# A two-layer decoder trunk: the conditioning sums move from VectorE to GpSimd, and the loads around them are re-ordered

## The chip, the cores and the metric

The kernel runs on one core of one Trainium2 chip. The metric is the device time of one execution in microseconds (us); lower is better. The engines named here are TensorE (PE in the profile), VectorE (DVE), ScalarE (ACT), GpSimd (POOL) and the queue of SyncE (SP), from which most transfers are issued.

## What is computed

One sequence of 512 tokens of width 1024 goes through two equal layers, all in 32-bit floats. In short:

```python
c_act = silu(c)
for l in range(2):
    mod = c_act @ ada_w[l] + ada_b[l]            # 1024 -> 6144: six rows of 1024
    sh1, sc1, g1, sh2, sc2, g2 = split(mod, 6)
    h = rms_norm(x, norm_mix_w[l]) * (1 + sc1) + sh1
    aq, ak, av, mqk, mv, mi, mf, mo, ga, gb = split_cols(h @ w_in[l])
    ya = sliding_window_attention(rope(norm(aq)), rope(norm(ak)), av) @ w_attn_up[l]
    mq, mk = silu(causal_depthwise_conv(mqk))     # width 4
    yb = (sigmoid(mo) * norm(mlstm(mq, mk, mv, mi, mf))) @ w_mlstm_up[l]
    x = x + g1 * ((sigmoid(ga) * ya + sigmoid(gb) * yb) @ w_out[l])
    h2 = rms_norm(x, norm_ffn_w[l]) * (1 + sc2) + sh2
    x = x + g2 * grouped_moe(h2)                  # 16 experts, 2 for each token
```

The change concerns the first line in the loop. `mod` is a vector times a 1024 x 6144 matrix: 24 MB of weights are read once per layer, for few operations on each.

## The kernel before

`ada_w` is cut into twelve pieces of 512 columns for each layer. A piece is 1024 x 512 floats, 2 MB, and lies in SBUF as 128 partitions x 8 rows k x 512 columns. Its product with the conditioning vector is made in two steps. `sum_ada` (L1396 to L1404, VectorE) forms, in each partition, the sum over k of the piece's row k times the column `cz[:, k]`: one TENSOR_SCALAR (L1401) and seven SCALAR_TENSOR_TENSOR (L1403), each 128x512. `mod_sum` (L955 to L963, TensorE) then adds over the 128 partitions with a matrix of ones, and `mod_chunk` (L1377 to L1395, VectorE) puts the result where it is used.

The first four pieces of layer 0 are worked off in a head by TensorE. The rest is the list `STREAM`: during layer l, pieces 4 to 11 of that layer (numbers n = 0 to 7, "own") and then pieces 0 to 3 of the last layer (n = 8 to 11, "next"). `ADA_AT` says behind which product on TensorE each `mod_sum` stands.

A layer's mixer part is written out as one order of TensorE's products (`group_order`), which share two PSUM banks in turn; `take` waits until the bank is free again, and `through(eng, name, i)` lets another engine wait until a product is done. The stages are: q and kv for four token tiles; the gates; then sixteen steps s, of which s = 0 to 7 are `mqk`, 8 to 11 `mv`, 12 to 15 `mo`. Beside the products the steps hold, on VectorE, the convolution `conv` (L1457, L1459) and its silu (L1465), and one attention unit each for s = 4 to 11: `att_max` (L1475 to L1480), exponentials on ScalarE, `att_norm` (L1488 to L1491), with TensorE's scores before and its transposes and outputs behind (L1037, L1049, L1060). `gate_rows` (L1508 to L1534) follows at s = 12. In the kernel before, `sum_ada` runs at the end of each even step s >= 2 on VectorE. Behind the sixteen steps come the transposes of the gate rows (`rT`, L1090), then eight steps with `ga` and `ya`, then eight with `gb` and `yb` (the second merge loop), then `wo`, the norm, the router, and the experts with their streamed weights.

GpSimd does little: the powers -1/2 of the norms (L570, L576), eight additions of 128x512 in the second merge loop (L590), and DMA issues (L593 to L596, L612, L630). It takes everything in order.

All pieces of `ada_w` go through one buffer, `ada_w8`, which is the token tile `xs` (x is kept in DRAM meanwhile, and comes back with `x_back`). The own sums are left in row 0 of that buffer. So a piece is loaded in two transfers: rows 1 to 7 as soon as the sum before is done, row 0 when TensorE has read that sum (L422 to L426). The other weights go through six slots of `weight_ring` (`SLOT`): q 3, kv 4, mqk0 5, mqk1 0, mv 1, mo 2, ga0 3, ga1 0, ya 1, yb 2, gb0 3, gb1 0, wo0 4, wo1 5. SP's queue issues these loads in order, each behind its wait.

Of the kernel before, what the change touches and what calls it, by code (L numbers as in the profile page):

```python
# [26 lines left out]
P = 128  # L27
# [49 lines left out]
def trunk(nc, x, c, positions, ada_w, ada_b, norm_mix_w, norm_ffn_w, w_in, b_igate, b_fgate,  # L77
# [30 lines left out]
    with ExitStack() as ctx:  # L108
# [63 lines left out]
        ada_w8 = as8(xs[:, :, :].rearrange("p i d -> p (i d)"))  # L172
        mrow = regU[:, 0:1024].rearrange("p (b n) -> p b n", b=2)

        def sum_buf(n):

            return ada_w8[:, 0, :] if n < N_OWN else regP[:, 512 * (n % 2):512 * (n % 2) + 512]
# [84 lines left out]
        ada_in = lsem("ada_in")  # L262
# [3 lines left out]
        pj_ready, mid_ready = lsem("pj_ready"), lsem("mid_ready")  # L266
# [84 lines left out]

        def start_layer(eng, l):

            wait_reg(eng, mix_cleared, l + 1)
# [10 lines left out]
        def _(sp):  # L365
# [41 lines left out]
            for name in ("q", "kv", "mqk0"):  # L407
                load(0, name)
            sp.wait_ge(head_sum, HEAD_ADA)
            for name in ("mqk1", "mv", "mo"):  # L410
                load(0, name)
            sp.sem_inc(mix_cleared, 1)

            with sp.Fori(0, DEPTH) as l:
                nxt = nc.s_assert_within(l + 1, 1, DEPTH - 1, skip_runtime_bounds_check_because="used where l < DEPTH - 1 only")

                def load_ada(n):
# [3 lines left out]
                    if n:  # L421
                        sp.wait_ge(mid_ready, n)  # L422
                    sp.dma_start(ada_w8[:, 1:KD, :], src[:, 1:KD, :]).then_inc(ada_in, 16)
                    if 1 <= n <= N_OWN:
                        through(sp, "ada", n - 1)
                    sp.dma_start(ada_w8[:, 0:1, :], src[:, 0:1, :]).then_inc(ada_in, 16)  # L426
# [4 lines left out]
                sp.dma_start(xsave.rearrange("(i p) d -> p i d", p=P), xs[:, :, :]).then_inc(x_kept, 16)  # L431
                wait_reg(sp, x_kept, l * 16 + 16)
# [6 lines left out]
                load(l, "ga0")  # L439
# [16 lines left out]
                load_ada(7)  # L456
# [17 lines left out]
                through(sp, "ya", 7)  # L474
                load_gate(0, 0)
# [3 lines left out]
                load_ada(9)  # L479
                load_ada(10)  # L480
# [800 lines left out]
        def _(dve):  # L1281
# [79 lines left out]
            with dve.Fori(0, DEPTH) as l:  # L1361
# [249 lines left out]
                for j in range(8):  # L1611
# [12 lines left out]
                    if j == 0:  # L1624
                        sum_ada(7)
# [213 lines left out]
```

## Time and profile before

| | us |
|---|---|
| median of 3 runs (1797.78 to 1802.51) | 1800.51 |
| the profiled execution | 1801.19 |
| its span in the trace | 1799.6 |
| PE busy | 1515.8 (84%) |
| DVE busy | 634.9 (35%) |
| ACT busy | 324.7 (18%) |
| POOL busy | 123.7 (7%) |

The span holds two layers. In layer 0 the mixer part reaches from about 50 to 560 us and the experts from there to about 890; in layer 1 from about 920 to 1430, and on to the end. In the timelines a row is: start, duration, engine, line, operation, output<-input, shape, count, and in brackets the engine's idle time before it with what ended it. An engine's row with a count above one is a run of such instructions.

### The profile page before, as it was taken

The page shows a single profiled execution, that of the slowest core. Times are in us where ns is not written, and L with a number is a line of the kernel's source. Part 1 is how long each engine was busy: PE and PEld are TensorE (multiplying, and loading weights), DVE is VectorE, ACT ScalarE, POOL GpSimd, SP SyncE. Part 2 cuts the span into 40 slices and gives each one's busy share as a digit, 9 for nine tenths or more (in the row PEclk, how much of TensorE's full clock was granted, in tenths as well). Part 3 has the DMA queues.
Part 4 walks back from the last instruction along what each step waited for, and adds up shares of the span by engine and source line. Part 5 has one row for each costly group of instructions (what it writes and reads, how often), then busy time and mean ns, then how long its engine had stood idle before and what let it go on. Part 6 is the DMA issues. An engine that isn't in the chain of part 4 may idle for free.

```text
span 1799.6 us, 18362 instructions
## 1 busy us (share of the span) xinstructions
PE 1515.8 (84%) x5723; PEld 681.1 (38%) x5724; DVE 634.9 (35%) x1581; ACT 324.7 (18%) x825; POOL 123.7 (7%) x157
## 2 busy tenths in 40 slices
PE   3898889998993799988549889899899739899994
PEld 1544434544442233333225344445444313333331
DVE  1356663334324122211134766343333321112222
ACT  3233311110001112211132233112000111111220
POOL 1000000001102000000021000000011010000001
PEclk9899989999997899999869999899999969999997
DMA  9942343125436599999871133320634369997994
GB/s 323 352 176 101 134 140 140 47 94 194 150 124 223 174 340 376 383 379 375 313 274 47 65 122 141 140 94 3 231 140 187 114 218 375 378 371 245 309 362 164
DMA packets 167467, 383.35 MB, mean 213 GB/s; under 512 B 12944, under 2 KB 15216, under 8 KB 167408
## 3 DMA queue, kind: packets, MB, share of 16 engines
q1 hardware_dynamic: 134224, 273.04, 43.0%
q0 software_dynamic: 21664, 83.89, 12.2%
q10 hardware_dynamic: 11520, 25.70, 4.7%
q8 instruction: 29, 0.48, 0.1%
q14 instruction: 30, 0.25, 0.0%
HBM read 346.95 MB, written 35.65 MB: 213 GB/s over the span
## 4 chain that ended last, share of the span: by engine, by line
PE 63%; DVE 11%; DMA 10%; issue 6%; SPq 5%; ACT 3%; POOL 1%; POOLq 0%; DVEq 0%; ACTq 0%
PE bank L993 21%; PE bank L1215 15%; PE bank L982 9%; PE bank L1227 6%; DMA weight_ring<-in_w_up_dram 5%; PE bank L1163 5%; DVE x_tokens L1403 4%; SPq L464 2%; DMA regA<-in_w_up_dram 2%; PE bank L1207 1%; DMA expert_rows<-merged_features 1%; SPq L467 1%; DVE weight_ring L1459 1%; PE bank L916 1%; ACT weight_ring L737 1%
## 5 line engine op out<-in xcount | busy, mean ns | idle before, releaser
L993 PE MATMUL bank<-h_features,weight_ring 128*128 128x512 f32 x768 | 350.0, 610 | 1.9 <-ACT regB L727 1.3
L1215 PE MATMUL bank<-weight_ring,merged_features 128*64 128x512 f32 x960 | 228.7, 632 | 32.4 <-DMA weight_ring<-in_w_up_dram 25.3
L993 PEld LDWEIGHTS bank<-h_features,weight_ring 128*128 128x128 f32 x768 | 148.7, 196 | 188.3 <-issue 188.0
L982 PE MATMUL bank<-weight_ring,h_features 128*128 128x512 f32 (+1 forms) x512 | 210.0, 570 | 6.4 <-ACT h_features L675 6.2
L1777 DVE TENSOR_TENSOR merged_features<-bank,merged_features 64x512 f32<-64x512 f32 x44 | 30.5, 693 | 381.1 <-ACT merged_features L861 381.1
L982 PEld LDWEIGHTS bank<-weight_ring,h_features 128*128 128x128 f32 x512 | 101.3, 201 | 102.7 <-issue 93.1
L1215 PEld LDWEIGHTS bank<-weight_ring,merged_features 128*64 128x64 f32 x960 | 74.4, 145 | 163.1 <-issue 158.5
L1215 PE MATMUL bank<-h_features,merged_features 128*64 128x512 f32 x256 | 117.3, 613 | 11.8 <-DMA regA<-in_w_up_dram 10.8
L1227 PE MATMUL bank<-weight_ring,merged_features 128*64 128x512 f32 x528 | 120.6, 598 | 1.6 <-DVE merged_features L1764 1.6
L1215 PE MATMUL bank<-regA,merged_features 128*64 128x512 f32 x256 | 117.7, 615 | 0.0
L1163 PE MATMUL bank<-weight_ring,merged_features 128*128 128x512 f32 x256 | 113.8, 608 | 3.0 <-POOL merged_features L590 3.0
L861 ACT ACTIVATE merged_features<-bank 64x512 f32<-64x512 f32 x46 | 27.1, 589 | 367.6 <-PE bank L1215 367.6
L1403 DVE SCALAR_TENSOR_TENSOR x_tokens<-x_tokens,c_padded 128x512 f32<-128x512 f32 x112 | 84.2, 752 | 4.0
L1163 PEld LDWEIGHTS bank<-weight_ring,merged_features 128*128 128x128 f32 x256 | 49.7, 195 | 65.6 <-issue 62.5
L852 ACT ACTIVATE merged_features<-bank,mod_cols,scale 128x64 f32<-128x64 f32 x192 | 61.9, 403 | 63.1 <-PE bank L1207 60.8
L1207 PE MATMUL bank<-ident,merged_features 64*128 64x64 f32 x384 | 34.9, 233 | 42.9 <-DMA merged_features<-expert_rows 42.9
L1764 DVE TENSOR_TENSOR merged_features<-bank,g_rows 128x512 f32<-128x512 f32 x46 | 31.8, 691 | 91.1 <-PE bank L1227 83.0
L1760 DVE TENSOR_SCALAR merged_features<-bank,scale,mod_cols 128x64 f32<-128x64 f32 x192 | 52.8, 337 | 31.3 <-PE bank L1207 29.8
L1215 PEld LDWEIGHTS bank<-h_features,merged_features 128*64 128x64 f32 x256 | 34.8, 141 | 74.4 <-issue 74.4
L993 PE MATMUL bank<-regB,weight_ring 128*128 128x512 f32 x128 | 57.4, 594 | 1.6 <-DVE regB L1630 1.6
L1207 PEld LDWEIGHTS bank<-ident,merged_features 64*128 64x128 f32 x384 | 28.2, 142 | 80.4 <-DMA merged_features<-expert_rows 43.1
L1227 PEld LDWEIGHTS bank<-weight_ring,merged_features 128*64 128x64 f32 x528 | 35.4, 136 | 60.1 <-issue 58.0
(313 smaller groups left out, 1425.4 us busy)
## 6 DMA issues: line engine op xcount, KB each, us to landing
weight_ring<-in_w_gate_dram SPq DMA_DIRECT2D x22, 2048.0 KB, 15.5
weight_ring<-in_w_up_dram SPq DMA_DIRECT2D x22, 2048.0 KB, 24.5
weight_ring<-in_w_down_dram POOLq DMA_DIRECT2D x22, 2048.0 KB, 13.8
x_tokens<-in_ada_w_dram SPq DMA_DIRECT2D x24, 1792.0 KB, 7.3
weight_ring<-in_w_in_dram SPq DMA_DIRECT2D x18, 2048.0 KB, 15.1
h_features<-in_w_gate_dram SPq DMA_DIRECT2D x10, 2048.0 KB, 17.6
regA<-in_w_up_dram SPq DMA_DIRECT2D x10, 2048.0 KB, 28.0
regB<-in_w_down_dram POOLq DMA_DIRECT2D x10, 1536.0 KB, 11.6
```

The source lines that it names most:

```text
L464: sp.dma_start(gate_w[p], of(w_gate, l, e)).then_inc(w_gu[p], 16)
L852: last = ac.activation(xT[:, k, :], ps[2][:, MB * k:MB * k + MB], ACT.Identity, scale=A2[:, k:k + 1], bias=modc[:, 24 + k:25 + k])
L982: ins = te.matmul(bank[:, 0:w], hT[:, k, P * i:P * i + P], wv[:, k, :], start=(k == 0), stop=(k == KD - 1))
L993: ins = te.matmul(bank[:, :], wv[:, k, c0:c0 + P], rhs[:, k, :], start=(k == 0), stop=(k == kn - 1))
L1163: ins = te.matmul(bank[:, :], merged[:, k, P * i:P * i + P], slot(f"wo{k // 4}", 4, D)[:, k % 4, 512 * h:512 * h + 512], start=(k == 0), s ...
L1207: ins = te.transpose(ps[(2, 6)[k % 2]][:, MB * k:MB * k + MB], xg[p][:, P * k:P * k + P], ident[MB * p:MB * p + MB, MB * p:MB * p + MB])
L1215: ins = te.matmul(ps[3][64 * part:64 * part + 64, :], xT[:, k, :], w[:, k, :], start=(k == 0), stop=(k == KD - 1))
L1227: ins = te.matmul(ps[5][64 * half:64 * half + 64, :], hxT[:, k, :], down_w[p][k][:, 512 * half:512 * half + 512], start=(k == 0), stop=(k ...
L1403: link(ve.scalar_tensor_tensor(acc, ada_w8[:, k, :], cz[:, k, 0:1], acc, ALU.mult, ALU.add))
L1760: last = ve.tensor_scalar(xT[:, k, :], ps[6][:, MB * k:MB * k + MB], A2[:, k:k + 1], modc[:, 24 + k:25 + k], ALU.mult, ALU.add)
L1764: ve.tensor_tensor(yb, ps[5][:, :], g2bc[:, :], ALU.mult).then_inc(y_taken, 1)
L1777: ve.tensor_tensor(hx, ps[3][64:P, :], hsil[64:P, :], ALU.mult).then_inc(hx_ready, 1)
```

## The change

The eight own sums of each layer move to GpSimd: one multiplication of the whole piece, 128 x 8 x 512, by the columns of `cz`, in place, and three additions that halve the rows (4 x 512, 2 x 512, 512 elements in each partition), each behind a wait for the one before. The four next sums stay on VectorE, now at steps j = 0, 1, 2, 3 of the second merge loop and no longer at 0, 2, 4, 6. A piece is loaded in one transfer, into one of four places (`ADA_SLOT`: `x` is the token tile, 3 and 0 are ring slots 3 and 0, `A` is `regA`). `ADA_AT` is shifted with it: the own pieces are read by TensorE behind mqk 4 and 6, mv 0 and 2, mo 0 and 2, ya 0 and 1, the next ones behind yb 1 to 4. On SP's queue ga0 and ga1 move behind the pieces that use their slots; mqk0, mqk1, mv and mo are loaded for both layers after the tokens of the layer are normalised and no longer during the experts of the layer before; and the small parameters of the next layer come after the weights of expert 2.

```diff
-ADA_AT = {("mqk", 3): 0, ("mqk", 5): 1, ("mqk", 7): 2, ("mv", 1): 3, ("mv", 3): 4, ("mo", 1): 5, ("mo", 3): 6,
-          ("ya", 1): 7, ("yb", 1): 8, ("yb", 3): 9, ("yb", 5): 10, ("yb", 7): 11}
+ADA_AT = {("mqk", 4): 0, ("mqk", 6): 1, ("mv", 0): 2, ("mv", 2): 3, ("mo", 0): 4, ("mo", 2): 5,
+          ("ya", 0): 6, ("ya", 1): 7, ("yb", 1): 8, ("yb", 2): 9, ("yb", 3): 10, ("yb", 4): 11}
+ADA_SLOT = ("x", 3, "x", 3, "x", 3, 0, "x", "x", "A", "x", "A")
...
+        def ada_there(eng, n):
+            eng.wait_ge(ada_in[ADA_SLOT[n]], 16 * ADA_SLOT[:n + 1].count(ADA_SLOT[n]))
+        def summed(eng, n):
+            if n < N_OWN:
+                eng.wait_ge(own_sums, n + 1)
+            else:
+                eng.wait_ge(next_sums, n - N_OWN + 1)
...
-            for name in ("q", "kv", "mqk0"):
-                load(0, name)
-            sp.wait_ge(head_sum, HEAD_ADA)
-            for name in ("mqk1", "mv", "mo"):
+            for name in ("q", "kv"):
                 load(0, name)
...
                 sp.dma_start(xsave.rearrange("(i p) d -> p i d", p=P), xs[:, :, :]).then_inc(x_kept, 16)
+                sp.wait_ge(head_sum, HEAD_ADA)
+                for name in ("mqk0", "mqk1", "mv", "mo"):
+                    load(l, name)
                 wait_reg(sp, x_kept, l * 16 + 16)
                 load_ada(0)
...
                 through(sp, "q", NT - 1)
-                load(l, "ga0")
+                load_ada(1)
...
-                load_ada(1)
+                through(sp, "ada", 0)
                 load_ada(2)
+                through(sp, "ada", 1)
+                load_ada(3)
                 through(sp, "mqk", 7)
-                load(l, "ga1")
-                load_ada(3)
+                load_ada(6)
+                through(sp, "ada", 2)
                 load_ada(4)
+                through(sp, "ada", 3)
+                load_ada(5)
                 through(sp, "mv", NT - 1)
                 load(l, "ya")
-                load_ada(5)
-                load_ada(6)
+                through(sp, "ada", 4)
+                load_ada(7)
+                through(sp, "ada", 5)
+                load(l, "ga0")
                 through(sp, "mo", NT - 1)
                 load(l, "yb")
-                load_ada(7)
+                through(sp, "ada", 6)
+                load(l, "ga1")
+                through(sp, "ada", 7)
                 load_ada(8)
...
+                def sum_ada(n):      # on GpSimd
+                    ada_there(pool, n)
+                    w = ada_home[ADA_SLOT[n]]
+                    po.tensor_tensor(w, w, cz[:, :, 0].unsqueeze(2).to_broadcast([P, KD, 512]), ALU.mult).then_inc(sum_step, 1)
+                    for t, half in enumerate((4, 2, 1)):
+                        pool.wait_ge(sum_step, 3 * n + t + 1)
+                        ins = po.tensor_tensor(w[:, 0:half, :], w[:, 0:half, :], w[:, half:2 * half, :], ALU.add)
+                        if half > 1:
+                            ins.then_inc(sum_step, 1)
+                    ins.then_inc(own_sums, 1)
...
                 for i in range(NT):
                     power(1 + i, rsq[:, 0:10], ssq[:, 0:10])
+                for n in range(N_OWN):
+                    sum_ada(n)
...
                     if s == 7:
                         dve.wait_ge(rows_zeroed, 16)
                         ve.memset(vaug[:, :, :, DM:DM + 1], 1.0)
-                    if s % 2 == 0 and s >= 2:
-                        sum_ada(s // 2 - 1)
-                mod_chunk(ADA_AT["mo", NT - 1])
...
-                    if j == 0:
-                        sum_ada(7)
...
-                    if j % 2 == 0:
-                        sum_ada(N_OWN + j // 2)
+                    if j < len(STREAM) - N_OWN:
+                        sum_ada(N_OWN + j)
```

## Rows read from the trace of the kernel before

**Rows 1.** The page: busy time by engine.

```profile
PE 1515.8 (84%) x5723; PEld 681.1 (38%) x5724; DVE 634.9 (35%) x1581; ACT 324.7 (18%) x825; POOL 123.7 (7%) x157
```

**Rows 2.** Waits of PE, 100 to 300 us: us in total, times, longest.

```profile
PE bank L916 <- DVEq L1404: 13.7, 4, 7.4
PE bank L960 <- DVEq L1404: 5.6, 2, 4.9
```

**Rows 3.** Lines L1401 and L1403: ns min/median/max, first and last start.

```profile
L1401 DVE TENSOR_SCALAR x_tokens<-x_tokens,c_padded x16: 476/481/487, 130.3 to 1173.5; 128x512 f32<-128x512 f32 x16
L1403 DVE SCALAR_TENSOR_TENSOR x_tokens<-x_tokens,c_padded x112: 750/752/754, 130.9 to 1178.7; 128x512 f32<-128x512 f32 x112
```

**Rows 4.** Timeline of PE, layer 0, columns as explained above.

```profile
110.27 7.13 PE L993 MATMUL bank<-h_features,weight_ring 128*128 128x512 f32 x16
...
257.86 1.87 PE L916 MATMUL bank<-ones,x_tokens 128*128 128x1 f32 x8 [7.38 <-DVEq L1404]
259.59 16.53 PE L982 MATMUL bank<-weight_ring,h_features 128*128 128x512 f32 x32
...
276.89 0.63 PE L1090 MATMUL bank<-ident,regA 128*128 128x128 f32 x4
```

**Rows 5.** POOL's groups by form: busy us, mean ns, idle before.

```profile
L590 POOL TENSOR_TENSOR merged_features<-merged_features,regU 128x512 f32<-128x512 f32 x16 | 20.2, 1263 | 169.1 <-DVEq L1638 169.1
L561 POOL MEMSET block_thresholds<- 128x1 f32 x7 | 0.3, 88 | 0.0
```

**Rows 6.** Timeline of POOL in layer 0.

```profile
102.41 1.95 POOL L570 TENSOR_TENSOR rstd_qk<-sum_sq_qk,minus_half 128x10 f32<-128x10 f32 x1 [8.37 <-DVEq L1374]
...
412.23 1.27 POOL L590 TENSOR_TENSOR merged_features<-merged_features,regU 128x512 f32<-128x512 f32 x1 [17.15 <-DVEq L1638]
...
444.93 1.26 POOL L590 TENSOR_TENSOR merged_features<-merged_features,regU 128x512 f32<-128x512 f32 x1 [9.04 <-DVEq L1638]
```

**Rows 7.** Timeline of DVE in the second merge loop.

```profile
412.23 1.54 DVE L1401 TENSOR_SCALAR regP<-x_tokens,c_padded 128x512 f32<-128x512 f32 x1 [0.25 <-DVE regU L1636]
...
433.70 0.69 DVE L1636 SCALAR_TENSOR_TENSOR regU<-regU,bank 128x512 f32<-128x512 f32 x1 [12.24 <-PE bank L993]
...
444.95 0.16 DVE L1382 COPY next_mod_cols<-bank 128x4 f32<-128x4 f32 x1 [0.26 <-PE bank L916]
```

**Rows 8.** Timelines of DVE and POOL between the layers.

```profile
916.76 1.29 DVE L1790 SCALAR_TENSOR_TENSOR x_tokens<-regA,gate_weights,x_tokens 128x1024 f32<-128x1024 f32 x1 [0.35 <-DMA regA<-expert_rows,slot_index]
...
916.65 0.56 POOL L576 TENSOR_TENSOR rstd<-sum_sq,minus_half 128x1 f32<-128x1 f32 x1 [1.50 <-DVEq L1338]
```

**Rows 9.** Timeline of DVE: q and k of the last token tile.

```profile
104.39 0.82 DVE L1427 TENSOR_TENSOR regA<-regA,rstd_qk 128x640 f32<-128x640 f32 x1 [2.12 <-POOL rstd_qk L570]
...
107.60 0.20 DVE L1442 COPY regA<-regA 128x64 f32<-128x64 f32 x1
```

**Rows 10.** Timeline of DVE: step s = 7, and `gate_rows`.

```profile
169.54 0.55 DVE L1457 TENSOR_SCALAR weight_ring<-regU,param_cols 128x512 f32<-128x512 f32 x1 [1.03 <-ACT regU L713]
170.12 2.33 DVE L1459 SCALAR_TENSOR_TENSOR weight_ring<-regU,param_cols,weight_ring 128x512 f32<-128x512 f32 x3
...
177.60 0.16 DVE L1488 TENSOR_TENSOR att_small<-att_small 128x4 f32<-128x4 f32 x1 [2.29 <-ACT att_small L739]
...
178.01 1.14 DVE L1491 TENSOR_SCALAR weight_ring<-weight_ring,att_small 128x256 f32<-128x256 f32 x4
...
242.39 0.67 DVE L1508 SCALAR_TENSOR_TENSOR merged_features<-merged_features 4x512 f32<-4x512 f32 x1
...
251.44 0.15 DVE L1534 TENSOR_TENSOR gate_small<-gate_small 4x4 f32<-4x4 f32 x1
```

**Rows 11.** DMA issues: count, KB each, median us to landing.

```profile
x_tokens<-in_ada_w_dram SPq DMA_DIRECT2D x24, 1792.0 KB, 7.3
```

**Rows 12.** The chain of work that ended last: start us, us, what.

```profile
884.53 0.70 DVE merged_features L1764
...
973.67 7.06 PE bank L993 x16
...
1771.70 0.70 DVE merged_features L1764
...
1794.40 1.29 DVE x_tokens L1790
```

**Rows 13.** Timeline of SP's queue.

```profile
561.14 1.64 SPq L464 DMA_DIRECT2D h_features<-in_w_gate_dram  x1
...
924.08 0.58 SPq L431 DMA_DIRECT2D x_kept<-x_tokens  x1
```

More of the change, by code:

```diff
@@ L171, in trunk @@
         head_w = [as8(ring[:, 0, :]), as8(ring[:, 1, :]), as8(ring[:, 2, :]), hT[:, :, :]]
-        ada_w8 = as8(xs[:, :, :].rearrange("p i d -> p (i d)"))
+        ada_home = {"x": as8(xs[:, :, :].rearrange("p i d -> p (i d)")), "A": as8(regA[:, :]), 0: as8(ring[:, 0, :]), 3: as8(ring[:, 3, :])}
         mrow = regU[:, 0:1024].rearrange("p (b n) -> p b n", b=2)
         def sum_buf(n):
-            return ada_w8[:, 0, :] if n < N_OWN else regP[:, 512 * (n % 2):512 * (n % 2) + 512]
+            return ada_home[ADA_SLOT[n]][:, 0, :] if n < N_OWN else regP[:, 512 * (n % 2):512 * (n % 2) + 512]
         ident = sb("ident", [P, P])
@@ L261, in trunk @@
         x_kept = gsem("x_kept_out")
-        ada_in = lsem("ada_in")
+        ada_in = {at: lsem(f"ada_in_{at}") for at in ada_home}
+        sum_step, own_sums, next_sums = lsem("sum_step"), lsem("own_sums"), lsem("next_sums")
         xg_in, y_out = [esem("xg_in0"), esem("xg_in1")], esem("y_out")
@@ L265, in trunk @@
         h1_ready, h1_low, h1_high = (lsem(n) for n in ("h1_ready", "h1_low", "h1_high"))
-        pj_ready, mid_ready = lsem("pj_ready"), lsem("mid_ready")
+        pj_ready = lsem("pj_ready")
         pj_free = [lsem("pj_free0"), lsem("pj_free1")]
@@ L420, in load_ada @@
                     src = cols8(ada_w, DEPTH - 1 if ahead else l, 512 * c_, 512)
[L421 to L426, printed above, removed]
+                    sp.dma_start(ada_home[ADA_SLOT[n]], src).then_inc(ada_in[ADA_SLOT[n]], 16)
                 wait_reg(sp, head_xn, l * NT + NT)
@@ L474, in _ @@
                 through(sp, "ya", 7)
+                load_ada(9)
                 load_gate(0, 0)
@@ L478, in _ @@
                 load(l, "wo1")
-                load_ada(9)
+                summed(sp, 8)
                 load_ada(10)
+                summed(sp, 9)
+                load_ada(11)
                 through(sp, "gb", 3)
                 load_gate(1, 1)
-                load_ada(11)
-                sp.wait_ge(mid_ready, len(STREAM))
+                summed(sp, 10)
                 sp.dma_start(xs[:, :, :], xsave.rearrange("(i p) d -> p i d", p=P)).then_inc(x_back, 16)
@@ L489, in _ @@
                 load_up(1, 1)
-                with sp.If(l < DEPTH - 1):
-                    sp.wait_ge(x_upd, NT)
-                    params(nxt)
                 sp.wait_ge(pj_ready, GI[("rl", 0)] + 1)
@@ L496, in _ @@
                 load_up(2, 2)
+                with sp.If(l < DEPTH - 1):
+                    sp.wait_ge(x_upd, NT)
+                    params(nxt)
                 wait_reg(sp, mix_done, l * 4 + 4)
@@ L510, in _ @@
                     load(nxt, "kv")
-                    wait_reg(sp, y_ready, blocks_through(sp, E - 2))
-                    load(nxt, "mqk0")
                     wait_reg(sp, gu_ready, blocks_through(sp, E - 1))
-                    load(nxt, "mqk1")
-                    load(nxt, "mv")
                     wait_reg(sp, y_ready, blocks_through(sp, E - 1))
-                    load(nxt, "mo")
                 with sp.If(l == DEPTH - 1):
@@ L955, in mod_sum @@
                 def mod_sum(n):
-                    pe.wait_ge(mid_ready, n + 1)
+                    summed(pe, n)
                     bank = take("ada", n)
@@ L1397, in sum_ada @@
                 def sum_ada(n):
-                    dve.wait_ge(ada_in, 32 * n + 32)
-                    acc = sum_buf(n)
-                    link(ve.tensor_scalar(acc, ada_w8[:, 0, :], cz[:, 0, 0:1], None, ALU.mult))
+                    ada_there(dve, n)
+                    acc, w = sum_buf(n), ada_home[ADA_SLOT[n]]
+                    link(ve.tensor_scalar(acc, w[:, 0, :], cz[:, 0, 0:1], None, ALU.mult))
                     for k in range(1, KD):
-                        link(ve.scalar_tensor_tensor(acc, ada_w8[:, k, :], cz[:, k, 0:1], acc, ALU.mult, ALU.add))
-                    ve.sem_inc(mid_ready, 1)
+                        link(ve.scalar_tensor_tensor(acc, w[:, k, :], cz[:, k, 0:1], acc, ALU.mult, ALU.add))
+                    ve.sem_inc(next_sums, 1)
                 ve.memset(conv_u[:, :, 0:3], 0.0)
```

## The prediction, on record before the changed kernel ran

> **What bounds the kernel now.** I read the page first: PE is busy for 84% of the span and POOL for 7% [rows 1], so only two things matter: what makes PE wait, and what the idle POOL would cost if it were used. The waits of PE between 100 and 300 us come next, because all own sums lie there. PE waits for the end of a sum (L1404) six times in layer 0, 13.7 + 5.6 = 19.3 us together, the longest 7.4 us [rows 2]. Then the timeline of PE: behind such a wait its products run slower. The 32 matmuls behind the longest wait take 16.53 us, where undisturbed ones take 7.13 us for 16 [rows 4], so 2.3 us are lost; four more groups of the stage lose less each, and I put all five at 7 us, an estimate. So the stage, which ends where the gate rows are transposed (276.9 us [rows 4]), would end at 276.9 - 19.3 - 7 = 250.6 us if no sum were ever waited for. That is the most that the change can take from this stage: 26 us in each layer. The reason for the waits is a full VectorE: a sum is 0.48 + 7 x 0.75 = 5.7 us of work, 6 us with its gaps [rows 3], in a step whose products take some 8 us.
>
> **Part 1, the sums leave VectorE.** Eight times 6 us of DVE work go in each layer, and with them, by themselves, the 26 us above. What replaces them must be priced on POOL.
>
> **Part 2, a sum on POOL.** It works through 4096 + 2048 + 1024 + 512 = 7680 elements in each partition. The nearest row is the 128x512 addition, 1263 ns [rows 5]. Taken in proportion this is 2.47 ns an element and 18.9 us for a piece. If the smallest POOL instruction, 88 ns [rows 5], is taken off as fixed cost, it is 2.29 ns and 18.0 us. I take 18.5: about 9.9 us for the multiplication, then 4.9, 2.5 and 1.3. Eight pieces are 148 us. POOL is free from 104.4 us (its last power of q and k ends then [rows 6]); TensorE reads the last own piece behind ya 1, at about 285 us even if nothing waits. So POOL by itself can keep up: each piece would be ready 5 to 20 us before it is asked for, and the speed of POOL alone costs nothing. A piece that was loaded behind the reading of the one before it lands 7.3 us (for 1792 KB [rows 11]) to 8 us after its issue, which is in that count.
>
> **Part 3, what a long POOL instruction does to VectorE.** This decides. In the second merge loop POOL's addition and VectorE's L1401 start together, and the rows are plain: POOL runs from 412.23 to 413.50 [rows 6], and the DVE instruction, which takes 0.48 us elsewhere in all 16 cases [rows 3], takes 1.54 us and ends 0.27 us after POOL's [rows 7]. It was held for the whole of POOL's instruction. All eight sums of that loop begin so. A DVE instruction that reads PSUM isn't held: the copy at 444.95 takes 0.16 us, although POOL adds from 444.93 to 446.19 [rows 6, 7]. So I take every DVE instruction with all operands in SBUF to be held while POOL computes, and those with a PSUM operand not. By this trace a hold lasts at most 1.26 us; with the change it lasts up to 9.9 us.
> The Trainium skill, page "SBUF — State Buffer", section "Who interferes with whom", says the same: DVE and GpSimd share one port pair, an exclusive lock for the whole instruction, which DVE needs in its 2-port modes and, against a GpSimd instruction that reads SBUF, with two SBUF inputs. On the held TENSOR_SCALAR the trace agrees (1.54 against 0.48 us); on two SBUF inputs no row decides, and [rows 8] shows one beside a tiny POOL instruction that isn't held.
>
> Which DVE work of the sixteen steps is of that kind? In a step with a convolution: L1457, three of L1459, the silu, and of the attention unit two small ones, one small addition and a run of four L1491, so ten groups if a run of instructions with no wait between them counts as one [rows 10]. Between two POOL instructions of one piece there is a wait; one such DVE group gets through, and POOL has the port again. So while POOL works on a piece (18.5 us, 20.5 with the groups let through), VectorE does four groups, about 40% of one step, instead of more than two steps.
>
> **The walk through layer 0**, with these rules (times are mine, starts from the rows):
> - Pieces 0 and 1 run from 104.4 us. VectorE has just begun with q and k of the last tile, 11 instructions from 104.39 to 107.8 us [rows 9], all in SBUF. One group for each POOL instruction gives their end at about 141.5 us. The `gsum` bank is freed behind them, so TensorE stops in front of the first transposes of q, at 117.4 us (the mqk 1 product ends then [rows 4]), and goes on at 142: +24.5 us.
> - Piece 2 lands 8 us after TensorE has read piece 0, piece 3 behind piece 1. Both fall on steps with a convolution, ten groups each: the convolution is held four times, and then the scores wait for `att_max`. Each piece adds 18 to 19 us: together +37.
> - Pieces 4 and 5 fall on mv and mo, where only the attention unit is held (multiplication, then the 4.9 and 2.5 us additions, in part beside products): +11 and +8.
> - Pieces 6 and 7 run into `gate_rows`, 24 instructions in SBUF from 242.39 to 251.6 us before [rows 10]. Four groups for each piece; the rest follows. The transposes of the gate rows wait for it: +25 for both.
> Sum: 24.5 + 37 + 19 + 25 = 106 us above the 250.6, so the stage ends at about 357 and not at 276.9: +80 us in each layer. Layer 1 has the same pattern (the same product starts at 973.67 [rows 12]), so 160 us.
>
> **Part 4, the second merge loop.** Four sums of 6 us at steps 0 to 3. VectorE waited 12.24 us for PE at step 2 [rows 7], and the pieces are loaded one step ahead; each sum is begun beside a POOL addition as before. x comes back earlier. I count nothing; if that cover were gone, a late sum would cost what it does before, up to 7 us.
>
> **Part 5, loads.** mqk0 to mo leave the experts' end. There the last rows are stored and gathered: from the last but one y row to the last addition layer 0 takes from 884.53 to 918.05, 33.5 us [rows 8, 12], and layer 1, where no such loads run, 1771.70 to 1795.7, 24.0 us [rows 12]. I count -9 us (0 to -9.5). In their new place they follow the store of x, 924.08 us in layer 1 [rows 13]; 8 MB in front of the first piece, mqk0 is needed at 973.67 [rows 12]: hidden by some 35 us. The parameters that now follow the weights of expert 2 don't hold a weight: the gate load goes out at 561.14 [rows 13] and waits for the router in any case; nothing (0 to -2). ga0 waits until piece 5 was read and lands 8 us later, well before the late gate rows are done; nothing.
>
> **Sum.** 1801.2 + 160 - 9 = 1952; the profiled execution lies 0.7 us above the median, so I predict 1951 us.
>
> **Rivals.**
> A. Only DVE instructions like the one seen held (TENSOR_SCALAR and COPY, SBUF to SBUF) are held; those with two SBUF inputs run on, as [rows 8] might mean. Then of q and k only the last two copies wait (+6 with the first convolutions), a piece holds L1457, the runs of L1491 and one small one, about 9 us for each of pieces 2 to 6 (+45), and `gate_rows` with its three TENSOR_SCALAR +12. 63 - 26 = 37 us a layer: 1801 + 74 - 9 = 1866. The same follows about if VectorE, once it has the port, keeps it through a chain.
> B. Faster: a long POOL instruction lets VectorE in between its elements, so that a hold stays at the 1.3 us seen. Its place is the multiplication; its price is under 1.3 us for each hold, hidden beside products. It decides if the holds of a step stay below about 3 us together, which is what a step gains when 6 us of sums leave every second one. Then both layers win 26 us, and the tail 9: 1801 - 52 - 9 = 1740. For it speaks only that no longer POOL instruction is in the trace.
> C. POOL takes the port again at once and nothing gets through in a piece. Four groups, some 3 us, more for each piece: 1951 + 2 x 8 x 3 = 1999.
> D. The sums do not do what they say, or POOL's broadcast operand is cheap: at half the price of an element (9 us a piece) the holds halve: 1801 + 2 x (53 - 26) - 9 = 1846.
>
> **Chances.** Forecast 0.45, A 0.25, C 0.12, D 0.07, B 0.11. The range has to take in A and C, and the bounds of the POOL price (18.0 to 18.9 us a piece, +-6 us): 1855 to 2010. Left out are B and most of D. What a measurement can tell from no change is 0.3%, 5.4 us. Faster 0.11, the same 0.02, slower 0.87.
>
> **What would show it.** L1427, L1457, L1459 and L1508 with maxima of 5 to 10 us instead of 0.8, 0.55, 0.75 and 0.7 us; POOL busy for some 148 us more a layer; PE's longest waits on VectorE between 104 and 360 us, with `gates` of the first transposes at 142 us; the gate rows' transposes at about 357 us. The prediction is wrong if L1459 keeps its 0.75 us (then A), if no DVE instruction is longer than 3 us (then B), or if a POOL multiplication takes far from 9.9 us.

## The result and the profile after

| | before | changed |
|---|---|---|
| median, 4 runs each | 1801.51 us (1797.78 to 1804.59) | 1907.08 us (1897.62 to 1909.16) |
| ratio to before | | 1.0577 (1.0535 to 1.0618) |
| the profiled execution / its span | 1801.19 / 1799.6 us | 1908.01 / 1906.4 us |

The change makes the kernel slower by 105.6 us, 5.8%. The prediction was 1951 us, with a range of 1855 to 2010 us. One of the four runs of `short_instructions` took 3196.73 us, for a reason that isn't known, and stands in none of the numbers below.

Line numbers behind about L170 are larger in the changed kernel; L1485, L1487 and L1493 are the convolution and its silu (before: L1457, L1459, L1465), L1503 to L1519 the attention unit, L1118 the transposes of the gate rows (L1090), L600 and L603 the new GpSimd sums.

The page of the changed kernel, busy time by engine, against [rows 1]:

```profile
PE 1533.8 (80%) x5723; PEld 691.6 (36%) x5724; DVE 718.3 (38%) x1453; ACT 324.4 (17%) x825; POOL 372.0 (20%) x221
```

DVE has 128 instructions fewer, the sixteen sums of 8, and is recorded as busy for 83 us more: the length of a record contains the time in which the instruction is held (experiment 3 has the same instructions without it). POOL gained 248 us for 16 pieces, 15.5 us for a piece.

Cut into stages by rows that both kernels have (the end of the last power of q and k, the transposes of the gate rows, the first gate and up product, the last but one y row), the difference lies in one place:

| stage | before | changed |
|---|---|---|
| start to the last power of q and k, layer 0 | 104.4 | 92.1 |
| to the gate rows' transposes, layer 0 | 172.5 | 235.5 |
| to the first expert product | 318.2 | 318.1 |
| to the last but one y row | 289.5 | 287.3 |
| to the last power of q and k, layer 1 | 91.2 | 85.5 |
| to the gate rows' transposes, layer 1 | 174.8 | 234.6 |
| to the first expert product | 317.6 | 317.3 |
| to the end | 331.5 | 336.0 |

The two stages of sixteen steps cost 123 us more together, the new places of the loads give back 12 us at the start and 6 us between the layers, and the experts differ by a few us either way. The last stage is longer by 4.5 us here, but it scatters: with the same loads it took 329.7 us in experiment 4 and 337.9 us in experiment 8.

POOL in the timeline of the changed kernel, layer 0 (columns as in front):

```profile
92.05 7.03 POOL L600 TENSOR_TENSOR x_tokens<-x_tokens,c_padded 128x4096 f32<-128x4096 f32 x1
99.16 9.05 POOL L603 TENSOR_TENSOR x_tokens<-x_tokens 128x2048 f32<-128x2048 f32 x3
108.17 7.03 POOL L600 TENSOR_TENSOR weight_ring<-weight_ring,c_padded 128x4096 f32<-128x4096 f32 x1
115.28 8.31 POOL L603 TENSOR_TENSOR weight_ring<-weight_ring 128x2048 f32<-128x2048 f32 x3
167.77 7.24 POOL L600 TENSOR_TENSOR x_tokens<-x_tokens,c_padded 128x4096 f32<-128x4096 f32 x1 [44.18 <-DMA x_tokens<-in_ada_w_dram]
```

And DVE beside it, the last tile of q and k, which took 3.4 us before [rows 9]:

```profile
99.80 4.87 DVE L1456 TENSOR_TENSOR regA<-regA,qk_norm_rows 128x512 f32<-128x512 f32 x1
104.59 2.42 DVE L1457 TENSOR_TENSOR regA<-regA,qk_norm_rows 128x128 f32<-128x128 f32 x1
107.05 1.26 DVE L1462 TENSOR_TENSOR regP<-regA,cos 128x80 f32<-128x80 f32 x1
108.23 7.07 DVE L1463 TENSOR_TENSOR regP<-regA,sin 128x80 f32<-128x80 f32 x1
115.22 0.23 DVE L1464 TENSOR_TENSOR regP<-regA,cos 128x80 f32<-128x80 f32 x1
115.38 4.53 DVE L1465 TENSOR_TENSOR regP<-regA,sin 128x80 f32<-128x80 f32 x1
```

Lay the two fences side by side. L1463, 80 elements in each partition, takes 7.07 us and ends 0.1 us behind the multiplication that began at 108.17; its neighbour L1464, of the same size, takes 0.23 us. The four short ones in a row take 1.26, 7.07, 0.23 and 4.53 us: here each boundary between two GpSimd instructions lets one or two through.

The waits of PE, 100 to 360 us, against [rows 2] (us in total, times, longest):

```profile
PE bank L1077 <- DVE regP L1528: 21.6, 3, 14.8
PE bank L1046 <- DVEq L1476: 19.8, 1, 19.8
PE bank L1065 <- DVEq L1506: 19.6, 2, 10.3
PE bank L1010 <- DVEq L1420: 4.7, 1, 4.7
```

None of them is for a sum: the 19.3 us of waits for L1404 are gone, and in their place PE waits for what VectorE does late, the freeing of a bank (L1476), the maxima of the scores (L1506), the copy of the transposed attention probabilities (L1528). PE's granted clock over the stage fell with it, from 0.94 to 0.80. The first row is the kernel before, the second the changed one:

```profile
104.40:276.90 172.50, 150.63 (x465) 70.59 (x463) 112.04 (x274) 51.56 (x138) 0.00 (x0) 0.94 0.31 109
92.00:328.00 236.00, 164.61 (x466) 79.02 (x464) 159.80 (x218) 51.16 (x138) 124.07 (x33) 0.80 0.26 93
```

(window, length, busy us and count of PE, PEld, DVE, ACT, POOL, granted clock, share of DMA, GB/s.) So of the 63 us that this stage lost, 14 are in PE's busy time, which is longer for the same products at the lower clock, and the rest is waiting.

### The profile page after: what moved, and what is told of

It reads as the page before. It is cut to its first block, busy times and chain, and to the rows that moved or that the text cites. A ratio compares the mean times of both kernels' runs of the same rounds, so it can differ in the third digit from the quotient of the medians.

```text
span 1906.4 us, 18248 instructions
## 1 busy us (share of the span) xinstructions
PE 1533.8 (80%) x5723; PEld 691.6 (36%) x5724; DVE 718.3 (38%) x1453; ACT 324.4 (17%) x825; POOL 372.0 (20%) x221
## 4 chain that ended last, share of the span: by engine, by line
PE 60%; DVE 16%; DMA 12%; issue 6%; ACT 3%; POOL 2%; SPq 1%; POOLq 0%; ACTq 0%; DVEq 0%
PE bank L1021 20%; PE bank L1243 14%; PE bank L1010 8%; PE bank L1255 6%; DMA weight_ring<-in_w_up_dram 5%; PE bank L1191 4%; DMA regA<-in_w_up_dram 4%; DVE weight_ring L1487 2%; DVE weight_ring L1519 2%; PE bank L1235 1%; DVE regA L1455 1%; DVE weight_ring L1485 1%; PE bank L944 1%; DMA expert_rows<-merged_features 1%; DVE regP L1463 1%
## 5 line engine op out<-in xcount | busy, mean ns | idle before, releaser
L1243 PE MATMUL bank<-weight_ring,merged_features 128*64 128x512 f32 x960 | 224.6, 623 | 22.3 <-DMA weight_ring<-in_w_up_dram 15.2
L1010 PE MATMUL bank<-weight_ring,h_features 128*128 128x512 f32 (+1 forms) x512 | 218.5, 587 | 17.4 <-DVEq L1420 10.0
L1243 PEld LDWEIGHTS bank<-weight_ring,merged_features 128*64 128x64 f32 x960 | 72.8, 143 | 150.5 <-issue 145.8
L1255 PE MATMUL bank<-weight_ring,merged_features 128*64 128x512 f32 x528 | 120.6, 599 | 1.6 <-DVE merged_features L1787 1.6
L621 POOL DMA_DIRECT2D weight_ring<-in_w_down_dram x22 | 17.6, 798 | 376.3 <-PE bank L1255 353.4
L600 POOL TENSOR_TENSOR x_tokens<-x_tokens,c_padded 128x4096 f32<-128x4096 f32 x8 | 56.9, 7113 | 144.5 <-DMA x_tokens<-in_ada_w_dram 144.5
L1487 DVE SCALAR_TENSOR_TENSOR weight_ring<-regU,param_cols,weight_ring 128x512 f32<-128x512 f32 x48 | 71.5, 1490 | 1.7
L603 POOL TENSOR_TENSOR x_tokens<-x_tokens 128x2048 f32<-128x2048 f32 (+2 forms) x24 | 68.4, 2851 | 1.9
L1243 PEld LDWEIGHTS bank<-h_features,merged_features 128*64 128x64 f32 x256 | 35.4, 144 | 89.8 <-issue 89.8
L600 POOL TENSOR_TENSOR weight_ring<-weight_ring,c_padded 128x4096 f32<-128x4096 f32 x8 | 56.4, 7044 | 55.0 <-DMA weight_ring<-in_ada_w_dram 55.0
L603 POOL TENSOR_TENSOR weight_ring<-weight_ring 128x2048 f32<-128x2048 f32 (+2 forms) x24 | 66.4, 2766 | 1.9
## 6 DMA issues: line engine op xcount, KB each, us to landing
weight_ring<-in_w_in_dram SPq DMA_DIRECT2D x18, 2048.0 KB, 15.3
```

The costliest lines, as they stand in the source:

```text
L600: po.tensor_tensor(w, w, cz[:, :, 0].unsqueeze(2).to_broadcast([P, KD, 512]), ALU.mult).then_inc(sum_step, 1)
L603: ins = po.tensor_tensor(w[:, 0:half, :], w[:, 0:half, :], w[:, half:2 * half, :], ALU.add)
L1010: ins = te.matmul(bank[:, 0:w], hT[:, k, P * i:P * i + P], wv[:, k, :], start=(k == 0), stop=(k == KD - 1))
L1243: ins = te.matmul(ps[3][64 * part:64 * part + 64, :], xT[:, k, :], w[:, k, :], start=(k == 0), stop=(k == KD - 1))
L1255: ins = te.matmul(ps[5][64 * half:64 * half + 64, :], hxT[:, k, :], down_w[p][k][:, 512 * half:512 * half + 512], start=(k == 0), stop=(k ...
L1487: link(ve.scalar_tensor_tensor(z, u[:, t:t + S], pc[:, 16 + 8 * t + m:17 + 8 * t + m], z, ALU.mult, ALU.add))
```

## The experiments

Three theories stood at the start. **Held**: a VectorE instruction with all operands in SBUF waits for the end of the GpSimd instruction that runs (this time is called the hold below). **Order**: the new load order and the shared slots make TensorE wait, whoever sums. **Too slow**: GpSimd delivers the sums too late.

**1. The own sums back on VectorE** (`own_on_vector`). The changed kernel, but:

```diff
-                for n in range(N_OWN):      # on GpSimd
-                    sum_ada(n)
...
+                    if s % 2 == 0 and s >= 2 and s // 2 - 1 < 8:      # on VectorE
+                        sum_ada(s // 2 - 1)
...
+                    if j == 0:
+                        sum_ada(7)
```

> The changed kernel with its eight own sums back on VectorE, at the places they had before; loads, buffers and the order of TensorE's readings stay changed. Theory 'held' (VectorE is held while a GpSimd instruction runs): the two stages of 235 us fall back to 150 to 172 us each, and the earlier start (12 us) and shorter expert end (8 us) stay: 1740 to 1780 us. Rival 'order' (the new load order or the shared slots make TensorE wait, whoever sums): it stays above 1850 us.

Measured: 1775.91 us (1769.57 to 1780.33), ratio to before 0.9852 (0.9812 to 0.9892). The stages take 168.5 and 169.0 us. So "order" falls: all that costs time in the change is who sums. What is left of the change (the loads, the buffers, the places of the readings) is even worth 1.5%.

**2. The loads alone** (`loads_only`). The kernel before, with

```diff
-            for name in ("q", "kv", "mqk0"):
+            for name in ("q", "kv"):
                 load(0, name)
-            sp.wait_ge(head_sum, HEAD_ADA)
-            for name in ("mqk1", "mv", "mo"):
-                load(0, name)
...
+                sp.wait_ge(head_sum, HEAD_ADA)
+                for name in ("mqk0", "mqk1", "mv", "mo"):
+                    load(l, name)
```

and without these four loads at the end of the experts.

> The kernel before, with only mqk0, mqk1, mv and mo loaded behind the store of x in both layers. Theory: the first queries start 12 us earlier, as in the changed kernel, and the end of the experts of layer 0 is 8 us shorter: 1800 - 20 = 1780 us. Rival: the 12 us at the start come from something else in the change (the buffers): then 1792 us.

Measured: 1783.36 us (1782.6 to 1790.87), ratio 0.9905 (0.9873 to 0.9937). The last power of q and k in layer 0 ends at 92.8 us instead of 104.4, as in the changed kernel: the loads do it. The end of the experts of layer 0 shrinks too, from 33.5 to 24.2 us. In the kernel before, PE stands behind the head, for SP's queue. This is its timeline:

```profile
53.65 3.33 PE L972 MATMUL bank<-ident,regA 128*128 128x128 f32 x16 [11.86 <-SPq L412]
```

and this is the same product in the changed kernel:

```profile
41.27 1.94 PE L1000 MATMUL bank<-ident,regA 128*128 128x128 f32 x16
```

The layer is opened for TensorE (`mix_cleared`) by SP behind the issue of the six weight loads, and the six issues took 30.2 us of SP's queue (1.0 us of it a wait for TensorE); in the changed kernel two stand in front of it, 10.6 us. The layer is then open before TensorE is through with the head (33.2 instead of 53.2 us), and TensorE goes on 12 us sooner, without a wait.

**3. GpSimd's instructions without their work** (`first_column_only`). In the changed kernel GpSimd multiplies and adds only the first of the 512 columns; the own sums are otherwise left out.

```diff
-                    po.tensor_tensor(w, w, cz[:, :, 0].unsqueeze(2).to_broadcast([P, KD, 512]), ALU.mult).then_inc(sum_step, 1)
+                    po.tensor_tensor(w[:, :, 0:1], w[:, :, 0:1], cz[:, :, 0].unsqueeze(2), ALU.mult).then_inc(sum_step, 1)
...
-                        ins = po.tensor_tensor(w[:, 0:half, :], w[:, 0:half, :], w[:, half:2 * half, :], ALU.add)
+                        ins = po.tensor_tensor(w[:, 0:half, 0:1], w[:, 0:half, 0:1], w[:, half:2 * half, 0:1], ALU.add)
```

> The changed kernel in which GpSimd multiplies and adds only the first of the 512 columns of each piece: the same instructions, waits and loads, almost no work, and own sums that are not the reference's. Theory 'held': no VectorE instruction is longer than 1 us in the sixteen steps; the stages take about 147 us and the whole 1730 us. Rival 'order': above 1850 us. A rival by which GpSimd is simply too slow gives 1730 us too; the next run tells it apart.

Measured: 1735.93 us (1732.91 to 1738.53), ratio 0.9623 (0.9594 to 0.9651). The stage takes 145.0 us in both layers:

```profile
92.00:238.00 146.00, 142.23 (x466) 67.29 (x465) 72.42 (x218) 50.99 (x137) 11.85 (x33) 1.00 0.42 151
```

PE is busy for 142 of 146 us and its clock is full. DVE needs 72 us for the same 218 instructions that are recorded with 160 us in the changed kernel: 87 us of that is being held. The stages can be compared, the whole time only roughly: with wrong sums the router places the tokens otherwise, and the run has 47 blocks of expert rows (L1787) where the changed kernel has 46. A block takes some 13 us, an estimate from the 289.5 us that 22 blocks take in layer 0 before.

**4. The same work in short instructions** (`short_instructions`). Eight multiplications and seven additions of 512 elements for each piece.

```diff
-                    po.tensor_tensor(w, w, cz[:, :, 0].unsqueeze(2).to_broadcast([P, KD, 512]), ALU.mult).then_inc(sum_step, 1)
+                    for k in range(KD):
+                        ins = po.tensor_tensor(w[:, k:k + 1, :], w[:, k:k + 1, :], cz[:, k:k + 1, 0].unsqueeze(2).to_broadcast([P, 1, 512]), ALU.mult)
+                    ins.then_inc(sum_step, 1)
...
+                        for k in range(half):
+                            ins = po.tensor_tensor(w[:, k:k + 1, :], w[:, k:k + 1, :], w[:, half + k:half + k + 1, :], ALU.add)
```

> The changed kernel with the same GpSimd arithmetic in instructions of at most 512 elements in each partition (eight multiplications, then 4 + 2 + 1 additions for each piece). Theory 'held': a VectorE instruction waits at most for one of them, 0.9 to 1.3 us, so the longest L1487 and L1519 fall from 7.4 to about 2 us, and the time lies at 1780 to 1840 us although GpSimd is busy for as long as before or longer. Rival 'GpSimd too slow': at or above 1907 us, since the pieces are ready no sooner.

Measured in three runs: 1823.41 us (1820.49 to 1824.31), ratio 1.0106 (1.0068 to 1.0143). GpSimd is busy for 422.7 us, 51 us more than in the changed kernel, and the kernel is 84 us faster. So "too slow" falls: what costs is the length of the hold. Two rows by source line, the changed kernel first (ns min/median/max):

```profile
L1487 DVE SCALAR_TENSOR_TENSOR weight_ring<-regU,param_cols,weight_ring x48: 750/752/7403, 126.2 to 1139.6; 128x512 f32<-128x512 f32 x48
```

and with short instructions:

```profile
L1490 DVE SCALAR_TENSOR_TENSOR weight_ring<-regU,param_cols,weight_ring x48: 750/1410/1643, 107.7 to 1073.5; 128x512 f32<-128x512 f32 x48
```

The longest fell from 7.4 to 1.6 us, while the median rose from 0.75 to 1.41 us: with short instructions VectorE and GpSimd take turns, one instruction each. (Three L1490 begin at 107.72, 109.39 and 111.06 us, and GpSimd's instructions behind them at 108.77, 110.55 and 112.11 us.) The stages take 196.0 and 192.3 us. Held a little each time, all the time, still costs 51 and 47 us above 145.

Not every instruction with its operands in SBUF is held. RECIPROCAL (L1520, one input) keeps its 178 to 179 ns in all 16 cases, six of them inside a GpSimd instruction that reads SBUF. Here is one, between two neighbours that are held (the same instructions take 0.16 and 0.35 us each in experiment 3); one of GpSimd's four ran from 237.68 to 238.72 us:

```profile
235.68 4.08 POOL L601 TENSOR_TENSOR weight_ring<-weight_ring,c_padded 128x512 f32<-128x512 f32 x4
237.04 0.70 DVE L1519 TENSOR_TENSOR att_small<-att_small 128x4 f32<-128x4 f32 x1 [2.30 <-ACT att_small L770]
237.78 0.18 DVE L1520 RECIPROCAL att_small<-att_small 128x4 f32<-128x4 f32 x1
237.99 1.93 DVE L1522 TENSOR_SCALAR weight_ring<-weight_ring,att_small 128x256 f32<-128x256 f32 x2
```

**5. Half of it** (`half_on_gpsimd`). Own sums 0 to 3 on VectorE behind steps 2, 4, 6, 8; GpSimd begins with the fifth.

```diff
-                for n in range(N_OWN):
+                pool.wait_ge(own_sums, 4)
+                for n in range(4, N_OWN):
                     sum_ada(n)      # on GpSimd
```

> The changed kernel with own sums 0 to 3 on VectorE (after steps 2, 4, 6, 8) and 4 to 7 on GpSimd, which begins when the first four are done. A dose: theory 'held' puts the cost of a GpSimd piece at what it meets. The stop at the start (33 us) and the two pieces beside the convolutions (20 us each) go, the holds beside the softmax of the last units and the gate rows stay (25 to 35 us a layer): stages of 185 to 200 us, 1800 to 1835 us in all. If the cost were even over the pieces, 90 us for eight, half would be 45 us above 145, which is 190 us too: the whole time doesn't tell these apart, the rows of the held instructions do.

Measured: 1835.34 us (1829.62 to 1840.75), ratio 1.0187 (1.0151 to 1.0223), 0.3 us above what was expected; stages 198.0 and 199.0 us. L1488, the convolution, keeps 752 ns as median and 754 as maximum, while the attention's normalisation is held as long as before:

```profile
L1520 DVE TENSOR_SCALAR weight_ring<-weight_ring,att_small x64: 281/348/7117, 139.1 to 1138.5; 128x256 f32<-128x256 f32 x48, 128x128 f32<-128x128 f32 x16
```

So the convolution, which no GpSimd piece meets any more, pays nothing, and the normalisation, which still meets some, pays as before. How much of the 53 us above 145 is hold, and how much comes from the four sums on VectorE, this run doesn't separate.

**6. GpSimd writes, but reads nothing** (`writes_only`). In place of multiplication and additions GpSimd fills the piece with zeros four times; the own sums are left out.

```diff
-                    po.tensor_tensor(w, w, cz[:, :, 0].unsqueeze(2).to_broadcast([P, KD, 512]), ALU.mult).then_inc(sum_step, 1)
+                    po.memset(w, 0.0).then_inc(sum_step, 1)
...
-                        ins = po.tensor_tensor(w[:, 0:half, :], w[:, 0:half, :], w[:, half:2 * half, :], ALU.add)
+                        ins = po.memset(w, 0.0)
```

> The changed kernel in which GpSimd, instead of multiplying and adding, fills the whole piece with zeros four times (four instructions of 4096 elements, about 3.4 us each by the price of the fill of 1024 elements in the trace of before; the own sums are zero and not the reference's). GpSimd is then busy for some 14 us a piece, as before, but reads nothing. If every VectorE instruction with all operands in SBUF waits for any GpSimd instruction, L1487 (two SBUF inputs) is held up to 3.4 us and the stage takes over 180 us. If only reading counts for those, L1487 keeps its 0.75 us and only L1485, L1519 and the copies are held: 150 to 165 us.

Measured in one run: stages 185.7 us. Its whole time, 1832.66 us, says little beside the others: with the sums at zero the router makes 50 blocks of expert rows and not 46. The timeline of DVE shows two kinds:

```profile
97.06 0.55 DVE L1469 COPY regA<-regA 128x128 f32<-128x128 f32 x1
97.64 3.50 DVE L1470 COPY regA<-regA 128x64 f32<-128x64 f32 x1
...
116.39 3.15 DVE L1485 TENSOR_SCALAR weight_ring<-regU,param_cols 128x512 f32<-128x512 f32 x1 [4.51 <-ACT regU L741]
119.58 2.33 DVE L1487 SCALAR_TENSOR_TENSOR weight_ring<-regU,param_cols,weight_ring 128x512 f32<-128x512 f32 x3
```

L1487, with two SBUF inputs, has 750/752/753 ns over all 48 cases. COPY and TENSOR_SCALAR from SBUF to SBUF are held, L1519 for up to 3.7 us. One row seems to speak against it: L1508, a TENSOR_TENSOR with two SBUF inputs of 4 elements, is recorded with 1.98 to 3.03 us in 4 of 16 cases. But each time it began 0.08 us behind a held L1507 and ended with it:

```profile
148.31 3.10 DVE L1507 TENSOR_SCALAR att_small<-att_small 128x4 f32<-128x4 f32 x1
148.39 3.03 DVE L1508 TENSOR_TENSOR att_small<-sinks,att_small 128x4 f32<-128x4 f32 x1
```

I read this as standing behind the held one in its own engine, not as a hold of its own; the other twelve take 0.15 to 0.17 us. So there are two kinds of hold: a GpSimd instruction that reads stops both kinds of VectorE instruction (two SBUF inputs, and COPY or TENSOR_SCALAR), one that only writes stops only the second kind. The expectation for that case, 150 to 165 us, was too low by 20 us: it took the small share of instructions for a small cost, but a unit of attention has a chain of them (L1507 and four of L1519), and those are what TensorE waits for (14.7 and 6.9 us of its waits in this stage are for the attention probabilities).
The Trainium skill, page "SBUF — State Buffer", section "Who interferes with whom", makes exactly this distinction: a VectorE instruction with two SBUF inputs contends with a GpSimd instruction that reads SBUF, not with one that only writes; one in a 2-port mode, which by that section COPY and TENSOR_SCALAR can enter, contends with either. The trace agrees, with 0.75 us for the one and up to 3.7 us for the other; the mode itself is in no row.

**7. The sums where VectorE has room** (`spread_on_vector`). All own sums on VectorE, each where a step has no convolution or no attention unit. The readings on TensorE and the loads of the pieces, of ga0, ga1 and gb0 move with them; the other loads stay as in the changed kernel.

```diff
+SUM_AT = {1: 0, 3: 1, 9: 2, 10: 3, 12: 4, 14: 5}
+SUM_AT_YA = {2: 6, 5: 7}
```

> All sums on VectorE, but own sums placed where its steps have room: 0 and 1 after steps 1 and 3 (no attention yet), 2 to 5 after steps 9, 10, 12, 14 (no convolution), 6 and 7 in the first merge loop; each read by TensorE one to three steps later (mqk 3, mqk 5, mv 2, mo 0, ya 0, 1, 3, 6). If the 24 us a layer that separate the run with the sums back on VectorE (168.5 us) from the one without work (145 us) are waits for late sums, the stage falls to 146 to 152 us and the whole to 1730 to 1745 us, 3% below the kernel before. If they come from VectorE's load as such, it stays at 1760 to 1775 us.

Measured: 1773.77 us (1767.86 to 1778.35), ratio 0.9841 (0.9814 to 0.9867), no better than experiment 1. By the expectation this would mean "VectorE's load as such". The stages fell to 156.8 and 155.0 us, from 168.5 and 169.0, and the stretch from there to the first expert product grew by 8 and 10 us. The timeline of PE shows another wait, and that the sums weren't late:

```profile
233.37 16.29 PE L1010 MATMUL bank<-weight_ring,h_features 128*128 128x512 f32 x32 [6.89 <-DVEq L1420]
```

L1420 is not a sum's end. It is the release of the PSUM bank, behind the copy out of it (`mod_chunk`), and VectorE gets to that copy only behind `gate_rows` and the next sum. In experiment 1 the longest waits (6.9, 5.5 us) were of that kind too, 18.6 us in layer 0 together.

**8. The same, with each copy ahead of the next sum** (`spread_banks_free`).

```diff
-ADA_AT = {("mqk", 3): 0, ("mqk", 5): 1, ("mv", 2): 2, ("mo", 0): 3, ("ya", 0): 4, ("ya", 1): 5,
-          ("ya", 3): 6, ("ya", 6): 7, ("yb", 1): 8, ("yb", 2): 9, ("yb", 3): 10, ("yb", 4): 11}
+ADA_AT = {("mqk", 2): 0, ("mqk", 4): 1, ("mv", 2): 2, ("mo", 1): 3, ("ya", 0): 4, ("ya", 1): 5,
+          ("ya", 4): 6, ("ya", 6): 7, ("yb", 2): 8, ("yb", 3): 9, ("yb", 4): 10, ("yb", 5): 11}
-SUM_AT = {1: 0, 3: 1, 9: 2, 10: 3, 12: 4, 14: 5}
-SUM_AT_YA = {2: 6, 5: 7}
+SUM_AT = {1: 0, 3: 1, 9: 2, 11: 3, 14: 4, 15: 5}
+SUM_AT_YA = {3: 6, 5: 7}
```

> The run with spread sums once more, with one thing mended. There the longest waits of TensorE (6.9, 4.7, 3.4, 1.9 us) are not for a sum but for a PSUM bank: VectorE copies the finished piece out of it (mod_chunk) only behind its next sum or behind gate_rows. Readings are moved to mqk 2 and 4, mv 2, mo 1, ya 0, 1, 4, 6 and yb 2 to 5 and sums to steps 1, 3, 9, 11, 14, 15 and to ya 3 and 5, so that each copy stands in front of the next sum. If the bank is the cause, the stage falls from 156 to about 148 us, the second merge loop by 5 us, and the whole to 1738 to 1750 us. If VectorE's load as such is the cause, it stays at 1766 to 1774 us.

Measured: 1756.06 us (1747.01 to 1756.68), ratio 0.9732 (0.9703 to 0.9761). The stages take 144.2 and 144.1 us, although VectorE still makes six of the eight sums in them, as in experiment 7: so it wasn't VectorE's load as such. No wait for L1420 is left in the stage of layer 0. The edit moves three sums to other steps as well; what each of the two is worth was not separated. With no sums at all the stage took 145.0 us, with two readings more in it, 1 us each. The whole is 6 us above the range that was expected. PE waits 7.2 us, in two pieces, for VectorE's merge, behind the sums in the first merge loop,

```profile
PE bank L1021 <- DVE merged_features L1648: 7.2, 2, 3.8
```

and from the gate rows to `wo` layer 0 takes 224.3 us, against 215.4 us in experiment 3; 3.4 of these 8.9 us are PE's busy time, with the two readings that moved there. The last stage, which differs from run to run, took 337.9 us in the profiled execution, against 331.7 us in experiment 7. This version beats both kernels: 2.7% below the one before, 7.9% below the changed one, with no GpSimd in the sums.

## Why the prediction was right

The direction, the mechanism and the place were right; the size was too large by 44 us. The time alone would not have told the forecast from rival A: 1907 us lies 44 below the forecast and 41 above A's 1866. It is the rows that decide. Point by point:

- **What the waits cost.** Without any wait for a sum the stage was put at 250.6 - 104.4 = 146.2 us. Experiment 3 has 145.0, experiment 8 has 144.2.
- **The price of a piece.** 18.5 us was taken, 15.3 to 16.5 us measured. The additions were right: 8.3 us for three, against 8.7. The multiplication took 7.03 us, not 9.9: 1.72 ns for an element, where the row of the addition gave 2.47. Whether the broadcast operand makes the difference, as rival D had it, or the operation, was not tried; the additions kept their price.
- **Who is held.** PSUM operands aren't held: right. L1503, which reads scores from PSUM and a mask from SBUF, keeps a maximum of 484 ns in the changed kernel. "Every DVE instruction with all operands in SBUF" was a little too wide: RECIPROCAL isn't held (experiment 4). It is short, and costs the sum nothing. Rival A, in which two SBUF inputs run on, is refuted for these GpSimd instructions by L1456 and L1487 above, and shown by experiment 6 to be right for one that only writes. Rival B falls with the record of 7.4 us, rival C with each piece in which a VectorE instruction got through between two of GpSimd's.
- **The signs.** Of the four lines that were to show maxima of 5 to 10 us, three do: 7.64 us (L1455, before L1427), 7.25 us (L1485) and 7.40 us (L1487). The fourth, the first of `gate_rows` (L1536, before L1508), has 0.84 us. POOL is busy for 124 us more a layer, not 148.
- **The walk.** Measured against experiment 3 by the start of each reading of an own sum in layer 0:

| up to | predicted, us above | measured, us above |
|---|---|---|
| reading of piece 0 | 24.5 | 24.7 |
| reading of piece 2 | 61.5 | 52.7 |
| reading of piece 4 | 80.5 | 80.1 |
| gate rows' transposes | 106 | 89.8 |

The last column counts from experiment 3, the second from the 250.6 us of the prediction. The stop of TensorE in front of the first transposes of q came where it was said: from 105.1 us on it waited 19.8 us for the bank that L1476 frees, and 2.8 us more behind it. Behind that two terms were mis-sized. The first is pieces 2 and 3: +37 was taken, 28.0 measured. The second is pieces 4 to 7: 19 + 25 = 44 was taken, 37.1 measured. In the table most of the second seems to lie behind the reading of piece 4 (25.5 taken, 9.7 measured), but piece 6 had been summed before that reading. VectorE ran through nearly all of `gate_rows` while GpSimd had nothing to do, from 293.7 us (the end of piece 6) to 302.2 us (piece 7 had landed); of 24 instructions one was held for long:

```profile
302.14 0.42 DVE L1561 TENSOR_SCALAR regA<-regA 4x512 f32<-4x512 f32 x1
302.60 6.87 DVE L1562 TENSOR_TENSOR gate_small<-gate_small 4x4 f32<-4x4 f32 x1
```

Instead piece 6, which follows piece 5 at once, met the last normalisation of the attention, four instructions that took 15.25 us:

```profile
274.81 15.25 DVE L1519 TENSOR_SCALAR weight_ring<-weight_ring,att_small 128x256 f32<-128x256 f32 x4
```

The prediction had counted such a run as one group; there each of them waited for itself (2.30, 1.42, 7.12 and 4.65 us). So that the walk is right to 0.4 us at piece 4 is luck: pieces 2 and 3 cost less than was taken, and piece 6, which the prediction put into `gate_rows`, already counts there.
- **The loads.** -9 us was taken, for the end of layer 0. The last rows there took 8.2 us less (25.3 instead of 33.5 us). For the second merge loop nothing was taken, and the stages in which it lies differ by 0.1 and 0.3 us. The 12 us at the start were not predicted: the walk priced the loads where they went to, and not the queue that they left (experiment 2).
- **Sum.** 1801.2 + 160 - 9 was predicted. Measured, from the table of stages: 1799.6 + 123 - 12 - 6 + 2 = 1907, the span 1906.4. Of the 44 us too much, 37 are in the two stages (160 against 123); the 12 us of the start are the rest, less 5 us by which the experts and the stretch between the layers came out worse than was taken.

## What to carry to other kernels

Before work is given to GpSimd, count the VectorE instructions beside it that have two inputs in SBUF, or that copy or scale from SBUF to SBUF: in this kernel each of them waited for the end of the GpSimd instruction that was reading SBUF. So an idle GpSimd is not a free one beside a chain of VectorE instructions that TensorE waits for, and if work must go there, it goes in short instructions (84 us here). A late consumer can be as costly as a late producer: look whether the wait is for the result or for the buffer that the result's reader frees. And when loads move, price the queue that they leave as well.

## What the runs showed of the hardware that was not expected

- A GpSimd multiplication of 4096 elements in each partition by an operand broadcast along 512 took 7.03 us, 1.72 ns an element; the addition of two whole operands took 4.5 us for 2048 elements, 2.2 ns, and 1.26 us for 512, 2.47 ns. In instructions of 512 elements beside a busy VectorE the multiplications took 1.12 to 1.20 us and the additions 1.34 to 1.47 us as means, with 1.03 and 1.26 us as the shortest: GpSimd is slowed too.
- Zero-filling 4096 elements took 3.5 us, and held COPY and TENSOR_SCALAR of VectorE from SBUF to SBUF (3.7 us at most), but not the instructions with two SBUF inputs (L1487: 753 ns at most), other than one that stood behind a held one.
- RECIPROCAL from SBUF to SBUF, one input, was not held by a GpSimd instruction that reads (178 to 179 ns in experiment 4).
- Where both engines have work queued, they alternate: with short instructions the median of a VectorE instruction of 0.75 us became 1.41 us. Whether a run of VectorE instructions without waits gets through as one differed: two in a row up to 115.45 us (0.23 us behind 7.07), one at a time in the normalisation at 274.81 us. What decides it was not tried.
